# Six weight blocks requested together, first denominators spread by matmuls, and separate tiles for the last outputs of an encoder block

## The diff under test

- The six first weight blocks get six staging tiles (`stg0`; four lie where later weights will) and are requested without waits in between, `gain` and the identity ahead of them, the tables of the bias behind the first two. In the prologue all of k comes before all of q.
- Row tiles for the squares: four instead of three; the mask of dilation 16 is loaded in step 11 and flipped in step 12 (before: steps 2 and 3). Inverse and diagonals are two functions.
- The first chunk's denominators are read as `[8, 512]`, added and inverted on eight partitions, and spread to 128 partitions by four matmuls with a selector. The denominators of all chunks are added and inverted once, within chunk 0. Before, both were done in four parts at the end of step 23, with the broadcast read from DRAM. The partial sums of the first chunk's four parts have tiles of their own. Step 23 takes 8 of the 16 gate groups between its units, before 12; the rest follow the last values.
- The last four output tiles have homes of their own (`xend`) and are loaded in chunk 7.
- `LEAD` is 0, so the branches `S < LEAD` aren't taken. Prologue groups rotate through four banks, before two; the gate groups after step 23 through six.

```diff
 def first_groups(S, p):
     if S == NSTEP:
-        return AHEAD[3 * p:3 * p + 2]
+        return AHEAD[2 * p:2 * p + 1]
...
+        def weights0(n):
+            col = MATS[n // 2][0]
+            src = win_d.ap()[512 * (n % 2):512 * (n % 2) + 512, col:col + 512].rearrange("(kc p) c -> p kc c", p=128)
+            SP.dma_start(out=stg0[n][:, :, :], in_=src).then_inc(sem(("stg0", n)), 16)
...
+        SP.dma_start(out=gain[:, :], ...)
+        SP.dma_start(out=identf[:, :], in_=ident_d.ap()).then_inc(sem("cident"), 16)
+        weights0(0)
+        weights0(1)
         SP.dma_start(out=rb_aug[0:32, :], in_=rb_d.ap()).then_inc(sem("cbias"), 16)
         SP.dma_start(out=onehot[0:33, :], in_=onehot_d.ap()).then_inc(sem("cbias"), 16)
-        SP.dma_start(out=gain[:, :], ...)
-        weights(0, 0)
-        weights(0, 1)
-        SP.dma_start(out=identf[:, :], in_=ident_d.ap()).then_inc(sem("cident"), 16)
+        SP.dma_start(out=valid[:, :], in_=valid_d.ap()).then_inc(sem("cvalid"), 16)
         SP.dma_start(out=anti, in_=anti_d.ap()).then_inc(sem("cident"), 16)
+        for n in range(2, 6):
+            weights0(n)
         sp.wait_ge("pvx", 3)
         for g in range(3):
             mask_out(g)
-        for n in range(2, 6):
-            weights(0, n)
...
         spill(4 * NSTEP - 1)
-        attention_in(0, 3)
-        for g in range(2, 4):
+        attention_in(0, 2, (0,))
+        attention_in(0, 3, (0,))
+        attention_in(0, 2, (2,))
+        spilled(95)
+        rows_in(2)
+        attention_in(0, 3, (2,))
+        for g in range(2):
             pooled_in(1, g)
+        denominators_in()
...
+                if c == 0 and oc == 3:
+                    pooled_in(1, 2)
+                    pooled_in(1, 3)
+                    reciprocals_out()
+                if c == 7 and oc == 2:
+                    for ti in range(4):
+                        res_in(7, ti)
...
+        def reciprocals(p):
+            pe.wait_ge("sel", 1)
+            pe.wait_ge("rec0", 1)
+            out = fill(("rp", p))
+            ins = PE.matmul(out, lhsT=sel[0:8, 128 * p:128 * p + 128], rhs=dr[0][0:8, :], start=True, stop=True)
+            filled(ins, ("rp", p))
...
+        def first_denominators(g):
+            r = (1, 4, 16)[g]
+            dve.wait_ge("dr" if g < 2 else "dr2", 32 if g < 2 else 16)
+            dve.wait_ge("drsum", g - 1)
+            total = dr[0][:, :].rearrange("h (b m r) -> h b m r", b=2, r=r)
+            DVE.tensor_tensor(out=total, in0=total, in1=dr[g][:, :].rearrange("h (b r m) -> h b m r", b=2, r=r), op=ALU.add)...
+            if g == 2:
+                dve.wait_ge("drsum", 2)
+                DVE.reciprocal(out=dr[0][:, :], in_=dr[0][:, :]).then_inc(sem("rec0"), 1)
...
         sums(4 * NSTEP - 1)
-        for key in AHEAD[12:14]:
+        for key in AHEAD[8:13]:
             evac(key)
-        attended(0, 2)
-        for key in AHEAD[14:]:
+        first_denominators(2)
+        for key in AHEAD[13:]:
             evac(key)
-        denominators(3)
-        pooled(1, 2)
-        pooled(1, 3)
-        attended(0, 3)
+        for p in range(4):
+            attended(0, p)
```

More of the change, by code:

```diff
@@ L112, in second_groups @@
     if S == NSTEP:
-        out.append(AHEAD[3 * p + 2])
+        out.append(AHEAD[2 * p + 1])
     else:
@@ L123, in second_groups @@
         out.append(("rb", BATCH_AT[now, p]))
-    if now in (2, 3):
-        out.append(("fl", now - 1, p))
+    if now in (2, 12):
+        out.append(("fl", 1 if now == 2 else 2, p))
     if (now, p) in COLUMNS_AT:
@@ L133, in prologue @@
     out = [("v", 0, t) for t in range(5)] + [("rb", 0), ("rb", 1)]
-    for p in range(4):
-        out += [("k", 0, p, i) for i in range(2)] + [("q", 0, p)]
+    out += [("k", 0, p, i) for p in range(4) for i in range(2)] + [("q", 0, p) for p in range(4)]
     return out + [("fl", 0, p) for p in range(4)] + [("rb", 2)]
@@ L178, in __init__ @@
                 u = 4 * S + p
[L179 to L184, removed]
+                if S < LEAD:
+                    if u:
+                        self.values(u - 1, 1)
+                    self.scores(u, 0)
+                    self.projections(first_groups(S + 1, p), 4)
+                    self.values(u, 0)
+                    self.scores(u, 1)
+                    self.projections(second_groups(S + 1, p), 4)
+                else:
+                    if u == 4 * LEAD:
+                        self.before_lead = [self.freed[b] for b in (2, 3)]
+                    self.scores(u, 0)
+                    self.scores(u, 1)
+                    if u > 4 * LEAD:
+                        self.values(u - 1, 0)
+                    if u:
+                        self.values(u - 1, 1)
+                    self.projections(first_groups(S + 1, p) + second_groups(S + 1, p), 2)
         for half in range(2):
             self.values(4 * NSTEP - 1, half)
-        self.projections(AHEAD[12:])
         for b in (2, 3, 4, 5):
-            self.freed[b] = ("exp", 4 * NSTEP - 1, b // 4)
+            self.freed[b] = ("exp", 4 * NSTEP - 1, 1 - (b - 2) // 2)
+        self.projections(AHEAD[8:], 6)
         for b in (6, 7):
             self.freed[b] = ("od", 4 * NSTEP - 1)
+        for p in range(4):
+            self.fill(("rp", p), 8)
+            self.mark(("rsg", 0, p), "rsg", free=("rp", p))
         for c in range(9):
@@ L209, in __init__, with fill @@
                     self.mark(("res", c - 1, oc), "res", free=("o", c - 1, oc))
-    def fill(self, key, nbank=2):
+    def fill(self, key, nbank):
         b = self.rot % nbank
@@ L395, in build_program, with st_of, res_tile, sums_of @@
     od = es.enter_context(nc.psum_tensor("p_od", [128, 2, T], F32))
-    banks = [t[:, :] for t in pj] + [st[0][:, 0, :], st[0][:, 1, :], st[1][:, 0, :], st[1][:, 1, :], od[:, 0, :], od[:, 1, :]]
+    banks = [t[:, :] for t in pj] + [st[1][:, 0, :], st[1][:, 1, :], st[0][:, 0, :], st[0][:, 1, :], od[:, 0, :], od[:, 1, :]]
+    def st_of(u, half):
+        return st[half if u >= 4 * LEAD else 0]
+    def res_tile(n):
+        if n < 28:
+            return xres[n % 3], ("xres", n % 3), 16 * (n // 3 + 1)
+        return xres_end[n - 28], ("xend", n - 28), 16
+    def sums_of(c, p):
+        if c == 0:
+            return ([ob[g][p] for g in range(3)] if p < 2 else obx[p - 2]), ("oin0", p), 48
+        return [ob[g][p % 2] for g in range(3)], ("oin", p % 2), 48 * ((4 * c + p) // 2 - 1)
     def bank(key):
@@ L531, in pooled_in, with attention_in @@
             SP.dma_start(out=ap2[g % 2][:, :], in_=ap_d.ap()[g, :, 512 * c:512 * c + 512]).then_inc(sem(("ap2", g % 2)), 16)
-        def attention_in(c, p):
+        def attention_in(c, p, groups=(0, 1, 2)):
             n, k = 4 * c + p, p % 2
-            if n >= 2:
+            tiles, name, _ = sums_of(c, p)
+            if c == 0 and p >= 2:
+                sp.wait_ge(*K.at["pv", 95, 1])
+            elif n >= 4:
                 sp.wait_ge("bt", n - 1)
[L537 to L543, removed]
+            if 0 in groups:
+                SP.dma_start(out=tiles[0][:, :], in_=os_d.ap()[0, p, :, 512 * c:512 * c + 512]).then_inc(sem(name), 16)
+                SP.dma_start(out=tiles[1][:, :].rearrange("p (r m) -> p r m", r=4),
+                             in_=os_d.ap()[1, p].rearrange("f (r m) -> f r m", r=4)[:, :, 128 * c:128 * c + 128]).then_inc(sem(name), 16)
+            if 2 in groups:
+                if c == 0:
+                    spilled(92 + p)
+                SP.dma_start(out=tiles[2][:, :].rearrange("p (r m) -> p r m", r=16),
+                             in_=os_d.ap()[2, p].rearrange("f (r m) -> f r m", r=16)[:, :, 32 * c:32 * c + 32]).then_inc(sem(name), 16)
             if c == 0:
                 return
-            sp.wait_ge(("reco", p), 16)
+            sp.wait_ge("reco", 16)
             for j in range(2):
@@ L610, in sp_program @@
                     weights(*CONV[S, p])
-                if S in (1, 2) and p == 2:
-                    mask_in(S)
+                if S in (1, 11) and p == 2:
+                    if S == 11:
+                        sp.wait_ge("sq", len(SQUARES))
+                    mask_in(1 if S == 1 else 2)
                 if S == 23 and p == 0:
                     sp.wait_ge(*K.at[("e",) + last_use[23]])
[L615 to L619, removed]
                 if S == 23 and p == 0:
+                    pooled_in(0, 0)
+                    pooled_in(0, 1)
                     for b in (62, 63):
                         spilled(b)
-                    for g in range(2):
-                        SP.dma_start(out=dt[g][:, :], in_=ds_d.ap()[g].rearrange("(p b) -> p b", b=256)).then_inc(sem("dt"), 16)
+                    rows_in(0)
+                    rows_in(1)
+                if S == 23 and p == 1:
+                    x_in(1, 2)
+                    x_in(1, 3)
                 if u:
                     spill(u - 1)
-                if S == 23 and p:
-                    attention_in(0, p - 1)
```

(115 more changed lines are left out.)

164 lines of the change are left out of this document (96 added, 68 removed).

## The program it belongs to

```python
def reference(x, norm_gain, w_in, ...):        # x (4, 8192, 1024), w_in (1024, 8192)
    h = _rmsnorm(x, norm_gain)
    a_in, a_gate, q, k, v, b_gp, g_logits = split(h @ w_in)
    y_a = (_multiscale_pool(a_in, w_pool, pool_scale) * silu(a_gate)) @ w_proj_a
    att = _dilated_attention(q, k, v, rel_bias)  # 3 groups of 8 heads, dilation 1, 4, 16,
                                                 # 129 keys per query; the groups are summed
                                                 # by their softmax denominators
    y_b = (att * silu(b_gp)) @ w_proj_b
    gates = sigmoid(g_logits + b_gate)
    merged = gates[0] * y_a + gates[1] * y_b
    return _rmsnorm(x + merged @ w_out, final_gain)
```

## Baseline

| | |
|---|---|
| measured | 1622.21 us median of 3 (1603.44 to 1757.71) |
| profiled execution | 1613.84 us |
| span of the slowest core, of all cores | 1612.8 us, 1582.2 to 1612.8 us |
| TensorE busy | 1405.8 us (87%) |
| VectorE, ScalarE, GpSimd busy | 796.5, 636.6, 320.8 us |
| chain that ended last | TensorE 70%, DMA 12%, VectorE 8%, issue 4% |

### Profiler output for the unedited kernel

One profiled execution on the slowest core, in us unless ns is written; L12 is line 12 of the kernel. 1 busy time (PEld: TensorE's weight loads), 2 busy tenths in 40 slices (PEclk: granted clock), 3 DMA queues, 4 the chain that ended last, 5 costly groups with the idle time before them and its releaser, 6 DMA issues.

```text
span 1612.8 us, 24717 instructions; the slowest of 8 cores (1582.2 to 1612.8 us)
## 1 busy us (share of the span) xinstructions
PE 1405.8 (87%) x8328; PEld 717.1 (44%) x8328; DVE 796.5 (49%) x1173; ACT 636.6 (39%) x854; POOL 320.8 (20%) x262
## 2 busy tenths in 40 slices
PE   2379999989997999899999994489999999999991
PEld 0134444444544454466666652134444444444440
DVE  1243445445444555454555555455656666664532
ACT  2115555664454433233333331023444444544441
POOL 1000111111011133010000002252323324242310
PEclk9689999999999999999999996799999999999996
DMA  9804765765587856998666454545756667564422
GB/s 224 199 27 90 179 174 151 188 170 124 108 169 156 166 120 124 156 149 148 115 112 95 90 115 130 126 108 135 196 150 171 161 185 171 153 181 127 116 71 99
DMA packets 211489, 226.91 MB, mean 141 GB/s; under 512 B 84528, under 2 KB 147517, under 8 KB 211238
## 3 DMA queue, kind: packets, MB, share of 16 engines
q1 hardware_dynamic: 159414, 155.07, 36.5%
q0 software_dynamic: 45024, 45.09, 20.5%
q10 hardware_dynamic: 6928, 25.17, 4.7%
HBM read 218.12 MB, written 50.94 MB: 167 GB/s over the span
## 4 chain that ended last, share of the span: by engine, by line
PE 70%; DMA 12%; DVE 8%; issue 4%; ACT 3%; SPq 2%; POOL 0%; DVEq 0%; ACTq 0%; POOLq 0%
PE p_pj L712 14%; PE p_pj L720 10%; PE p_pj L728 10%; PE p_st L835 6%; PE p_od L824 4%; PE p_st L846 3%; PE p_st L857 3%; PE p_od L835 3%; PE p_pj L835 3%; PE p_st L808 3%; PE p_st L793 3%; DMA s_xb<-x_res 2%; DMA s_xres<-x 2%; DMA s_rowb<-x 2%; DMA d_scr<-s_odb 2%
## 5 line engine op out<-in xcount | busy, mean ns | idle before, releaser
L955 ACT ACTIVATE s_psb<-p_st 128x1024 bf16<-128x1024 f32 x192 | 186.1, 1021 | 230.3 <-PE p_st L808 228.1
L1160 DVE TENSOR_TENSOR s_pmb<-s_psb,s_masks 128x1024 bf16<-128x1024 bf16 x192 | 133.2, 694 | 115.4 <-ACT s_psb L955 67.0
L728 PE MATMUL p_pj<-s_xnb,s_ws 128*128 128x512 bf16 x512 | 125.1, 388 | 38.2 <-DVE s_kb L1080 37.9
L712 PE MATMUL p_pj<-s_ws,s_xnb 128*128 128x512 bf16 x552 | 134.4, 390 | 20.4 <-DVE s_ws L1025 19.0
L720 PE MATMUL p_pj<-s_xnb,s_ws 128*128 128x512 bf16 (+1 forms) x672 | 132.5, 346 | 10.0 <-ACT s_va L938 5.5
L1080 DVE TENSOR_TENSOR s_kb<-p_pj,s_rb 128x512 bf16<-128x512 f32 (+2 forms) x148 | 83.7, 577 | 112.8 <-PE p_pj L720 112.8
L1344 POOL TENSOR_TENSOR s_merged<-s_mg 128x512 bf16<-128x512 f32 x64 | 87.4, 1366 | 254.0 <-DVE s_mg L1203 254.0
L1322 POOL TENSOR_SCALAR s_ws<-s_stg,s_gain 128x512 bf16<-128x512 f32 x48 | 75.9, 1591 | 268.5 <-DMA s_stg<-w_in 268.5
L1168 DVE COPY s_odb<-p_od 128x1024 f32<-128x1024 f32 x96 | 116.9, 1218 | 21.8 <-DMA d_scr<-s_odb 21.4
L1353 POOL TENSOR_TENSOR s_o<-s_o,s_o 128x512 f32<-128x512 f32 x64 | 103.4, 1616 | 93.5 <-DMA s_o<-o_scr 88.9
L1091 DVE TENSOR_TENSOR s_qb<-p_pj,s_rb 128x512 bf16<-128x512 f32 x64 | 44.2, 690 | 139.4 <-PE p_pj L728 139.4
(11 more groups left out here) (143 smaller groups left out, 2117.0 us busy)
## 6 DMA issues: line engine op xcount, KB each, us to landing
o_scr<-s_odb SPq DMA_DIRECT2D x192, 128.0 KB
s_o<-o_scr SPq DMA_DIRECT2D x96, 256.0 KB, 5.9
s_rowb<-x ACTq DMA_DIRECT2D x45, 512.0 KB, 9.7
s_stg<-w_in SPq DMA_DIRECT2D x18, 1024.0 KB, 15.3
s_xt<-x_nat SPq DMA_DIRECT2D x32, 512.0 KB, 6.5
s_xres<-x SPq DMA_DIRECT2D x32, 512.0 KB, 4.9
out<-s_xres SPq DMA_DIRECT2D x32, 512.0 KB, 3.0
s_xb<-x_res POOLq DMA_DIRECT2D x16, 768.0 KB, 17.1
```

Of the source, the lines that this page charges most:

```text
L712: ins = PE.matmul(out, lhsT=x[:, dc, 128 * t:128 * t + 128], rhs=w[:, 2, dc, :] if kind == "v" else wai[:, dc, :], start=(dc == 0), stop=( ...
L728: ins = PE.matmul(out[:, q0:q0 + n], lhsT=w[:, 1, dc, 128 * p:128 * p + 128], rhs=x[:, dc, c0:c0 + n], start=(dc == 0), stop=(dc == 7))
L955: ACT.activation(out=psb[n % 2][:, :, :], in_=st[half][:, :, :], func=AF.Exp, scale=0.125).then_inc(sem("exp"), 1)
L1160: DVE.tensor_tensor(out=pmb[n % 2][:, :, :].rearrange("p j (a q) -> p j a q", a=2), in0=psb[n % 2][:, :, :].rearrange("p j (a q) -> p j a ...
```

## A guess before measuring

TensorE was taken to set the pace except at three places where it idles; 1613 - 24 (start) - 35 (middle) - 27 (end) = 1527 us, between 1507 and 1555 us, faster by over 2% at 0.94.

## Measured

The edit saved 3.8% of the run time.

The changed kernel takes 1551.0 us (median of 4, 1547.78 to 1727.4) beside 1614.01 us (median of 4, 1603.44 to 1757.71) for the kernel before: ratio 0.9624, 95% interval 0.9522 to 0.9725, so faster.

The account below looks back on a forecast made before the run.

Parts of the forecast that it names:

- 24 us at the start: Start: first scores at about 77 us rather than 101.79 us, with all six weight blocks asked for at once; 24 us less.
- 35 in the middle: 960 to 1060 us: TensorE's 45 us of idle behind denominators going through DRAM falls to 10 us; 35 us less.
- 27 at the end: After the last output matmuls on the chain: early-loaded tiles bring the end to about 1585 us by the old clock.
- come in behind them: Start: about 11 MB need some 50 us at 214 GB/s; second x block and fold weights land after those.
- the forecast's 77 us: Start: estimated time of the first scores, which start at 101.79 us in the kernel before.
- those 10 us: Middle: idle kept for last spill, its return, GpSimd sums and later denominators read in the merge stage's first block.
- The chain's four loads of output tiles: End: after 1562.74 us four tiles load one after another, the last from 1600.85 us; own early-loaded tiles remove this.
- the eight output groups and one finish: End: only eight output matmul groups and one finish remain after the early loads; end at about 1585 us, 27 us less.
- Between the three places: Away from start, middle and end TensorE sets the pace, and the change leaves that work as it is.
- The way to no gain: Weight queue starves first x block and rows, VectorE stalls as before; only the end gains: about 1590 us; within 2% 0.05.

## Afterwards

### Why the prediction was right in direction and 24 us too low

The forecast was 1527 us as the sum of three gains, 24 us at the start, 35 in the middle, 27 at the end. The kernel takes 1551.0 us (1614.01 before). The cause of the gain is what was forecast, idle time of TensorE taken out at three places that don't touch one another: on the slowest cores the span fell by 64.7 us (1612.8 to 1548.1), and TensorE's busy time by only 6.0 us of that (1405.8 to 1399.8). With the end alone put back the kernel took 1569.26 us; with the start put back too, 1587.89 us; the kernel before in that session took 1605.46 us. So each part is worth some 18 us by the medians (16 to 23 us by the ratios to the kernel before of the same session): none failed, and all three were sized too high.

1. **Start: 24 us forecast, 16.7 us on the median of the eight cores (first scores 102.2 to 85.5 us), 18.6 us by the time.** The step that was mis-sized was that, once the first weights, x block and rows are in, the rest "come in behind them" at no cost. Some 17 MB move through the queues in the first 80 us in both kernels, with the DMA engines at a share near 1.0 for most of that time. The changed kernel no longer waits for weights there; the last to land of what the first scores need is the mask block. It was asked for at 47.89 us, 1.63 us behind GpSimd's request for the second x block, and landed only at 80.42 us, while that block, the fold weights and more rows, asked for by GpSimd and ScalarE, moved too. The Trainium skill, "DMA: Bandwidth & Descriptors", section "Issuing engines are not separate DMA queues", says that transfers of all issuing engines run on the same 16 DMA engines and interleave; the trace agrees, in that this load of SyncE took 32.53 us behind requests of other engines. Where the mask block was asked for before GpSimd's blocks or at most 0.23 us behind them, on 5 of 40 cores in the traces of five kernels with this order of requests, it landed in 4.7 to 7.6 us and the first scores came at 75.9 to 78.3 us, which is the forecast's 77 us; on the other cores they came at 81.2 to 88.5 us. Putting the mask block ahead of the weights as well only made the weights late: then a weight block landed at 80.98 us, the first scores came at 97.2 us and the kernel took about 10 us longer. A kernel that holds back the second x block and the fold weights on all cores was not run, so what it would save in the time of the slowest core stays open.

2. **Middle: 35 us forecast, 20.9 us on the median of the eight cores (623.0 to 602.1 us from the first scores of the last attention step to the end of the output matmuls), 16 to 18 us when measured alone.** Three terms were mis-sized, and one gain was not counted; the numbers are those of the slowest cores.
   - The idle time that stays up to the first gate of the merge stage was put at 10 us and is 17.3 us (46.5 before, up to the end of the last wait for the attention sums): mainly 7.7 us in which a spill, the store of a unit's outputs to DRAM, took 11.99 us to land and held VectorE's copy of the next outputs, and 9.1 us for the last denominators.
   - The four spreading matmuls were counted as free: with 8 rows, 512 columns and float32 they took 7.16 us, 1.79 us each, at a granted clock of 0.50 (the 1.2 GHz level) after TensorE had idled 9.1 us. The bf16 matmuls of 512 columns right behind them, at the same clock, took 3.53 / 8 = 0.44 us, those of the merge stage at full clock 1.73 / 8 = 0.22 us. The Trainium skill, "FP8 and Floating Point Precision", section "TensorE Precision Notes", says that true float32 takes four passes; four times 0.44 us would be an estimated 1.76 us, so the trace agrees.
   - The later denominators, moved into the first chunk of the merge stage, were counted within those 10 us. In that chunk TensorE's wait for the next normed rows rose from 5.3 to 9.1 us; whether these denominators or the loads behind them lengthen it was not tested.
   - Not counted was that the same 236 matmuls of this stretch were busy for 43.92 us before, at a granted clock of 0.76, and for 43.98 - 7.16 = 36.8 us after, at 1.00 and then 0.79.

   Together, 29.2 us less idle and 7.1 us less busy, against 7.16 us of spreading and 3.8 us of longer wait, make 25.3 us, and the stretch fell by 25.6 us (631.0 to 605.4). Asking for the output weights after this stretch cut the wait for the copy from 7.7 to 1.6 us, but the wait for the denominators rose from 9.1 to 13.4 us and the time stayed (ratio 0.9617 beside 0.9624): the round trip of the last denominators sets this end. What each edit in the middle is worth by itself was not tested.

3. **End: 27 us forecast, 19.8 us on the median of the eight cores (32.6 to 12.8 us behind the output matmuls), 22.4 us on the chain of the slowest cores (50.1 to 27.7 us behind the last output matmuls that it meets), 18 to 22 us by putting it back.** The chain's four loads of output tiles went as forecast. That the eight output groups and one finish alone would pace the rest was wrong: VectorE ran residual and final scaling of a tile in order, with the squares on ScalarE between them, 4.7 us a tile against 3.45 us of output matmuls. With the final scaling moved behind the next tile's residuals the part behind the output matmuls fell from 12.8 to 7.4 us, about what the forecast lacks.

4. **Between the three places nothing was lost, as forecast.** The 23 steps between took 837.1 us on the median of the eight cores before and 831.9 us after, within their scatter. The way to no gain, queues that starve the first x block and a VectorE that stands as long as before, didn't come true as a whole, though parts of it show, in the mask block's 32.53 us, the spill's 11.99 us and the 3.8 us that came back in the first chunk of the merge stage.

### What to carry to other kernels

When requests are moved forward, add up all bytes that the queues hold until the stage starts, over all engines that issue, and ask which block that the stage needs is last in that sum. Then look at who asks just before it: here the same 512 KB block landed in 5.5 us or in 32.5 us, depending on whether another engine's loads were asked for 1.6 us ahead of it. When a wait is taken out, the idle time that stays is that of the next chain behind it, so price that chain from rows, with its small matmuls in their own type and at the clock that they will find, and follow work that is moved out of the wait to where it is done. A tail isn't at the pace of its matmuls until the in-order programs of the engines behind them leave the turn between two engines.

### What the runs showed that was not expected

- A load of the same 512 KB mask block took 4.7 to 7.6 us on cores where it was asked for before GpSimd's 2.3 MB or at most 0.23 us behind them, and 27.3 to 32.6 us on cores where it was asked for 0.9 to 4.1 us behind.
- Three stores of 8 KB each, asked for behind four weight blocks: the first stood 9.54 us in issue, and they took 9.27 us more to land.
- Work that keeps its size became cheaper: the same 236 matmuls were busy for 43.92 us at a granted clock of 0.76 and for 36.8 us at 1.00 and then 0.79, once TensorE idled less between them.
- The span varies from core to core by about 30 us in one execution (1518.7 to 1548.1 us), the first scores by 11 us (75.9 to 87.2 us), so a change of one stretch is read from the median of the eight cores, not from the two slowest.
